# A hybrid decoder step: row turns moved off the DMA queues, and group 0 reordered

## The diff under test

TensorE turns the normed rows of groups 1 to 3 (four units per group, in the bank ring of the group before, with VectorE evicting and multiplying by `g_mix`), all key tiles and all B tiles. The MLP rows are stored in another column order, read back as rows, turned in 32x32 blocks by VectorE (`h2_turn`), stored, and loaded with the blocks in place (`load_h2`); `up` then reads 16 runs of 32 columns. The first loads all go through SyncE's queue in one order. The list of each engine in group 0 is rearranged: ScalarE's squares of group 1 stand later, the folds between other units, and the B branch of group 0 uses a ring of eight banks.

```diff
 # TensorE
+            def xt_next(g, t):
+                b, free = banks.one(("xt", g, t), S["hT"], xi(g, t))
+                for f in free:
+                    h.wait_ge(*f)
+                h.wait_ge(S["xn"], xni(g, t))
+                o = ps[:, b, :].bitcast(BF16).rearrange("p (k n) -> p k n", k=8)
+                for k in range(8):
+                    i = h.transpose(out=o[:, k, :], in_=xn[t % 2][:, k * 128:(k + 1) * 128], identity=ident_b)
+                i.then_inc(S["x_tr"], 1)
...
             def r_a(g, t):
-                if not by_dma(k):
-                    h.wait_ge(S["ktT"], kti(k) - 1)
-                    for n in range(4):
-                        i = h.transpose(out=psT[:, n, :], in_=kt[:, n, c:c + 128], identity=ident_b)
-                    i.then_inc(S["kt_tr"], 1)
+                h.wait_ge(S["ktT"], kti(k) - 1)
+                for n in range(4):
+                    i = h.transpose(out=psT[:, n, :], in_=kt[:, n, c:c + 128], identity=ident_b)
+                i.then_inc(S["kt_tr"], 1)
...
             def recurrence_and_a(g):
-                if g in (0, 3):
-                    r_p(4 * g)
+                r_p(4 * g)
...
                 ya_unit(g, 4)
+                if g < 3:
+                    xt_next(g + 1, 0)
                 ga_unit(g, 6)
...
-            meta_state()
-            banks.n = 4
-            recurrence_and_a(0)
+            banks.ring(4, 0)
+            first_recurrence_and_a()
+            banks.freed[4:] = [(S["ob"], obi(2)), (S["ob"], obi(3)), (S["Tst"], 5), (S["ktT"], kti(3))]
...
 # ScalarE, group 0
+                ga_ev(0, 0)
+                o_sq(0)
+                ktT_ev(1)
+                row_ev(0)
+                ga_ev(0, 1)
+                o_sq(1)
+                x_sq(1, 0)
+                ga_ev(0, 2)
...
-            h.dma_start(out=pk, in_=pack).then_inc(S["pk_in"], 16)
-            h.dma_start(out=xsp[0:16, :], in_=xs).then_inc(S["sp_in"], 16)
-            h.dma_start(out=xsp[16:32, :], in_=meta).then_inc(S["sp_in"], 16)
...
 # VectorE
-            def hT_scale(g, ks):
+            def h2_turn(g, t):
+                h.wait_ge(Shr[i], hri(g, t))
+                if t >= 2:
+                    h.wait_ge(Shb[i], hri(g, t - 2))
+                h.transpose(out=hblk[stage_of(g)][i][0:rows, :], in_=hrow[stage_of(g)][i][0:rows, :]).then_inc(S["hB"], 1)
...
                 norm1(k + 3)
+                if g < 3:
+                    hT_ev(g + 1, 0)
                 ya_ev(g, 5)
...
-                    n = m - (5 if g == 0 else 3)
-                    if g < 3 and n in (0, 1):
-                        hT_scale(g + 1, range(4 * n, 4 * n + 4))
+                    if g < 3 and m in (0, 4):
+                        hT_ev(g + 1, 2 + m // 4)
...
 # GpSimd
+            h.wait_ge(S["dlt"], 4)
+            for m in range(3):
                 pool_sums(0, m)
             sm(0)
+            pool_sums(0, 3)
...
-            load_wo()
             x_rs(1, 1)
...
             x_rs(1, 3)
+            load_wo()
...
 # SyncE
-                h.dma_start_transpose(out=hT[g % 2][:, :, 128 * t:128 * t + 128], in_=xn[t % 2]).then_inc(Sxt[t % 2], 16)
...
-                    h.dma_start_transpose(out=ktA[:, n], in_=kt[:, n, 32:544]).then_inc(S["kA_in"], 16)
...
-                h.dma_start_transpose(out=obT[:, :, 128 * (k % 4):128 * (k % 4) + 128], in_=ob[k % 2]).then_inc(Sob[k % 2], 16)
...
-                    h.dma_start_transpose(out=h2, in_=h2d[512 * g:512 * g + 512, :]).then_inc(Sh2l[g], 16)
...
+                h.dma_start(out=hrow[stage_of(g)][i][0:rows, :], in_=h2d[r0:r0 + rows, :]).then_inc(Shr[i], 16)
+                h.dma_start(out=h2t[r0:r0 + rows, :], in_=hblk[stage_of(g)][i][0:rows, :]).then_inc(Shb[i], 16)
+                src = h2t[512 * g:512 * g + 32 * n, :].rearrange("(a j) (r n) -> r j a n", a=n, r=4)
+                for r in range(4):
+                    h.dma_start(out=h2[hT_of(g)][lane(r), 0:n].rearrange("p a k n -> p a (k n)"), in_=src[r]).then_inc(Sh2l[g], 16)
...
-            for t in range(4):
-                load_n(0, t)
+            load_n(0, 0)
+            h.dma_start(out=pk, in_=pack).then_inc(S["pk_in"], 16)
+            load_n(0, 1)
+            h.dma_start(out=xsp[0:16, :], in_=xs).then_inc(S["sp_in"], 16)
+            h.dma_start(out=xsp[16:32, :], in_=meta).then_inc(S["sp_in"], 16)
+            load_n(0, 2)
+            load_n(0, 3)
```

More of the change, by code:

```diff
@@ L69, in __init__, with ring @@
         self.home = {}
+    def ring(self, n, at):
+        self.at = at
+        self.n = n
     def one(self, unit, sem, value):
@@ L133, in build_program @@
         Sy = [es.enter_context(nc.semaphore(f"y_out{i}")) for i in range(4)]
-        Sxt = [es.enter_context(nc.semaphore(f"xt_in{i}")) for i in range(2)]
+        Shr = [es.enter_context(nc.semaphore(f"hr_in{i}")) for i in range(2)]
+        Shb = [es.enter_context(nc.semaphore(f"hb_out{i}")) for i in range(2)]
         Ssl = [es.enter_context(nc.semaphore(f"s0_in{i}")) for i in range(4)]
@@ L162, in build_program @@
         wo = view(take(16384), 8192, BF16).rearrange("p (c n) -> p c n", c=8)
-        o_h = [take(8704), take(8448)]
+        o_h = [take(8704), take(8704)]
         hT = [view(o_h[0], 8 * 544, BF16).rearrange("p (k n) -> p k n", k=8), view(o_h[1], 8 * 528, BF16).rearrange("p (k n) -> p k n", k=8)]
@@ L274, in build_program @@
         gfin = view(o_S, 1024, F32)
-        h2 = view(o_h[0], 4096, BF16).rearrange("p (k n) -> p k n", k=8)
-        h23 = hT[1]
+        h2 = [view(o_h[i], 17 * 256, BF16).rearrange("p (a k n) -> p a k n", a=17, k=8) for i in range(2)]
+        hrow = [[view(o_h[i] + 2048 * j, 1024, BF16) for j in range(2)] for i in range(2)]
+        hblk = [[view(o_h[i] + 4096 + 2048 * j, 1024, BF16) for j in range(2)] for i in range(2)]
         WDN = ((0, 4), (4, 4), (8, 4), (12, 6), (18, 6), (24, 8))
@@ L333, in kti, with hbi, hri, hT_of @@
         def kti(k):
-            return k + 2 if k < 4 else k - 6
+            return k + 2
         def bti(k):
[L339 to L351, removed]
+            return k + 1
         def h2i(g, t):
             return 16 * (2 * g + t // 2 + 1)
+        def hbi(g, t):
+            return 4 * g + t + 1
+        def hri(g, t):
+            return 16 * (2 * g + t // 2 + 1)
+        def hT_of(g):
+            return 1 if g == 3 else 0
+        def stage_of(g):
+            return 1 if g else 0
         def xuse(kind, g):
@@ L433, in f_first @@
                     for m in range(4):
+                        if half == 0 and m == 1:
+                            xt(0, 2)
                         if half == 0 and m == 2:
+                            h.wait_ge(S["f2_in"], 16)
+                        if half == 0 and m == 3:
                             xt(0, 3)
-                            h.wait_ge(S["f2_in"], 16)
                         if half == 1 and m == 0:
@@ L707, in sample_rows, with first_recurrence_and_a @@
                 i.then_inc(S["sos_tr"], 1)
+            def first_recurrence_and_a():
+                og_unit(0, 0)
+                meta_state()
+                og_unit(0, 1)
+                r_a(0, 0)
+                og_unit(0, 2)
+                fold_wa(0)
+                og_unit(0, 3)
+                fold_wa(1)
+                og_unit(0, -1)
+                fold_wa(2)
+                r_o(0, 0)
+                fold_wa(3)
+                ga_unit(0, 0)
+                r_a(0, 1)
+                sample_pool()
+                rows_out(u_s, 0)
+                ga_unit(0, 1)
+                ya_unit(0, 0)
+                r_o(0, 1)
+                sample_pool_turned()
+                ga_unit(0, 2)
+                r_p(0)
+                r_a(0, 2)
+                ya_unit(0, 1)
+                ga_unit(0, 3)
+                r_o(0, 2)
+                ya_unit(0, 2)
+                ga_unit(0, 4)
+                r_p(1)
+                r_a(0, 3)
+                ya_unit(0, 3)
+                ga_unit(0, 5)
+                r_o(0, 3)
+                ya_unit(0, 4)
+                xt_next(1, 0)
+                ga_unit(0, 6)
+                r_p(2)
+                ya_unit(0, 5)
+                ga_unit(0, 7)
+                ya_unit(0, 6)
+                xt_next(1, 1)
             def recurrence_and_a(g):
@@ L806, in b_and_samples @@
                     yb_samples()
-            for t in (0, 1, -1, 2):
+            for t in (0, 1, -1):
                 xt(0, t)
@@ L818, in _ @@
             q_unit(0, 1)
+            q_unit(0, 2)
             meta_keys()
-            q_unit(0, 2)
             q_unit(0, 3)
-            meta_state()
-            banks.n = 4
-            recurrence_and_a(0)
+            banks.ring(4, 0)
+            first_recurrence_and_a()
+            banks.freed[4:] = [(S["ob"], obi(2)), (S["ob"], obi(3)), (S["Tst"], 5), (S["ktT"], kti(3))]
+            banks.ring(8, banks.at % 4)
             b_and_samples(0)
+            banks.ring(4, 0)
             for g in range(1, 4):
@@ L864, in up_unit @@
```

(158 more changed lines are left out.)

161 lines of the change are left out of this document (49 added, 112 removed).

## The computation

```python
h = rmsnorm(x) * g_mix
u, q, f, v, og, ga, gb = split(h @ w_in)      # 512,512,512,512,512,1024,1024 columns
# branch A: trailing means of u over 2/4/8/16 rows, a linear map per group, then w_a
ya = (pool_mix(u) @ w_pool * pool_scale) @ w_a
# branch B: gated recurrence of 4 heads (128 x 128 state), k = 1 - f, output norm, gate, w_b
S_t = diag(f_t) S_{t-1} + k_t (outer) v_t ;  o_t = S_t^T silu(q_t)
yb = (headnorm(o) * silu(og)) @ w_b
x = x + (sigmoid(ga) * ya + sigmoid(gb) * yb) @ w_out
h2 = rmsnorm(x) * g_mlp
x = x + relu(h2 @ w_up)**2 @ w_down            # 1024 -> 4096 -> 1024
y = rmsnorm(x) * g_final
```

## Where the time went without the edit

| what | value |
|---|---|
| time, median of 3 (lowest, highest) | 899.26 us (897.97, 899.41) |
| span of the profiled execution, slowest core | 900.3 us |
| spans of the eight cores | 893.2 to 900.3 us |
| TensorE (PE) busy | 856.2 us, 95% |
| VectorE (DVE) busy | 419.5 us, 47% |
| ScalarE (ACT) busy | 328.6 us, 36% |
| GpSimd (POOL) busy | 210.7 us, 23% |
| bytes moved by DMA | 97.74 MB |

### Its profile

One profiled execution on the slowest core, in us unless ns is written; L12 is line 12 of the kernel. 1 busy time (PEld: TensorE's weight loads), 2 busy tenths in 40 slices (PEclk: granted clock), 3 DMA queues, 4 the chain that ended last, 5 costly groups with the idle time before them and its releaser, 6 DMA issues.

```text
span 900.3 us, 14430 instructions; the slowest of 8 cores (893.2 to 900.3 us)
## 1 busy us (share of the span) xinstructions
PE 856.2 (95%) x4724; PEld 421.4 (47%) x4810; DVE 419.5 (47%) x703; ACT 328.6 (36%) x585; POOL 210.7 (23%) x285
## 2 busy tenths in 40 slices
PE   3987989999999999999999999999999999999997
PEld 2655644444444444454444444444444444444444
DVE  4775437585667658673554213442134321334232
ACT  3565426363545535442143302333023321233311
POOL 5163230654244541734300100001000010000200
PEclk9998999999999999999999999999999999999999
DMA  8999924546273734997799812102123001300011
GB/s 177 171 174 208 192 85 165 139 98 169 92 199 88 158 102 158 194 181 130 147 204 206 136 71 80 38 1 60 61 86 80 1 24 47 117 1 1 9 42 47
DMA packets 84692, 97.74 MB, mean 109 GB/s; under 512 B 39677, under 2 KB 56701, under 8 KB 84604
## 3 DMA queue, kind: packets, MB, share of 16 engines
q1 hardware_dynamic: 68988, 65.84, 26.0%
q0 software_dynamic: 15280, 30.41, 22.5%
q10 hardware_dynamic: 352, 0.56, 0.3%
HBM read 92.34 MB, written 26.11 MB: 132 GB/s over the span
## 4 chain that ended last, share of the span: by engine, by line
PE 85%; DMA 8%; DVE 2%; issue 2%; POOL 2%; ACT 0%; POOLq 0%; SPq 0%; DVEq 0%; another core or an unknown queue 0%; ACTq 0%
PE ps L865 24%; PE ps L927 23%; PE ps L420 14%; PE ps L557 6%; DMA arena<-w_in 5%; PE ps L478 5%; PE ps L501 3%; DMA arena<-xp 2%; PE ps L917 2%; PE ps L516 2%; PE ps L417 2%; PE ps L418 1%; DMA arena<-sth 1%; DVE arena L1394 1%; DVE arena L1532 1%
## 5 line engine op out<-in xcount | busy, mean ns | idle before, releaser
L865 PE MATMUL ps<-arena 128*128 128x512 bf16 x1003 | 220.7, 379 | 1.2 <-issue 0.2
L927 PE MATMUL ps<-arena 128*128 128x512 bf16 x940 | 207.0, 379 | 1.9 <-DMA arena<-w_down 0.7
L420 PE MATMUL ps<-arena 128*128 128x512 bf16 x658 | 154.6, 382 | 6.0 <-DVE arena L1532 3.0
L865 PEld LDWEIGHTS ps<-arena 128*128 128x128 bf16 x1024 | 100.0, 98 | 121.0 <-issue 0.9
L927 PEld LDWEIGHTS ps<-arena 128*128 128x128 bf16 x960 | 93.8, 98 | 114.5 <-issue 1.6
L1777 DVE TENSOR_TENSOR arena<-arena 128x512 bf16<-128x512 f32 x128 | 88.4, 692 | 120.2 <-ACT arena L1308 120.1
L1308 ACT ACTIVATE arena<-ps 128x512 f32<-128x512 f32 x128 | 76.4, 597 | 143.8 <-PE ps L865 137.0
L1903 POOL TENSOR_SCALAR arena<-arena 128x1 f32<-128x1 f32 (+2 forms) x67 | 15.2, 227 | 446.5 <-ACT arena L1321 405.7
L1321 ACT ACTIVATE arena<-arena 128x1024 bf16<-128x1024 f32 (+3 forms) x35 | 36.1, 1031 | 193.1 <-DVE arena L1804 172.9
L420 PEld LDWEIGHTS ps<-arena 128*128 128x128 bf16 x672 | 64.9, 98 | 82.8 <-issue 9.0
L1804 DVE SCALAR_TENSOR_TENSOR arena<-ps,arena 128x1024 f32<-128x1024 f32 x15 | 19.3, 1284 | 116.4 <-PE ps L927 116.3
(11 more groups left out here) (174 smaller groups left out, 865.3 us busy)
## 6 DMA issues: line engine op xcount, KB each, us to landing
arena<-xp SPq DMA_DIRECT2D x32, 512.0 KB, 5.0
arena<-w_in POOLq DMA_DIRECT2D x8, 1024.0 KB, 27.6
x1d<-arena SPq DMA_DIRECT2D x16, 512.0 KB, 4.1
arena<-w_up POOLq DMA_DIRECT2D x8, 1024.0 KB, 16.0
arena<-x1d SPq DMA_DIRECT2D x16, 512.0 KB, 4.7
y_p<-arena SPq DMA_DIRECT2D x15, 512.0 KB, 2.9
h2d<-arena SPq DMA_DIRECT2D x16, 256.0 KB, 2.7
arena<-sth SPq DMA_DIRECT2D x16, 256.0 KB, 4.1
```

Of the source, the lines that this page charges most:

```text
L420: i = h.matmul(ps[:, b, :], lhsT=w, rhs=H[:, k, 0:512], start=(k == 0), stop=(k == 7))
L865: i = h.matmul(ps[:, b, :], lhsT=W[:, k, c:c + 128], rhs=h23[:, k, 0:512] if g == 3 else h2[:, k, :], start=(k == 0), stop=(k == 7))
L927: i = h.matmul(ps[0:rows, b + half, :], lhsT=aT[:, f, 128 * t:128 * t + rows], rhs=wdn[f][:, half * 512:(half + 1) * 512], start=(f == 0), ...
```

## Timing with the edit

The edit cost 1.7% of the run time.

The changed kernel takes 914.81 us (913.61 to 915.55, 4 runs) against 899.34 us (897.97 to 899.44, 4 runs) before, a ratio of 1.0173 with a 95% interval of 1.0159 to 1.0188: 15.5 us slower.

What follows compares the result with a forecast made beforehand. TensorE was taken to bound the kernel wherever the change acts. About 16 us removed less 10.4 added (8.4 for turns, 2 for new waits) gave a gain of about 5.5 us: 893.5 us, range 885 to 904.

Steps and rivals of the forecast that it cites:

- one group ahead: MLP rows pass through VectorE and memory one group before they are needed, so the path stays hidden: zero added.
- what group 0 would give back: Most of TensorE's winnable idle time and half clock lies in group 0; about 16 us removed over all groups.
- ScalarE's stop of 4.6 us: TensorE's wait for the gated A branch, behind ScalarE's square of a group 1 row tile; 4.6 us removed.
- the way to the other side: Group 0 waits move to the next late weight block, half of 16 us stays, costs paid fully: 903 us; slower 0.23.
- 2 and 1.5 for the clock: Half rate after ScalarE's stop, about 2 us; clock recovery with gains and bank waits of groups 1 to 3, some 1.5.
- 2.3 for the gains: TensorE's waits for gains of the turned rows at the start of groups 1 to 3, 2.3 us, should mostly go.
- 2 for the ring: The wider bank ring in group 0 may give 2 us.
- 1 for the first loads: The new load order may save 1 us of TensorE's first wait of 14.3 us.
- The turns on TensorE: 152 added passes for row, key and B tiles, four in 0.22 us: 8.4 us added.
- The stretch of 60 us: A stretch placed in group 1, TensorE busy for 59.10 of 60 us, so work added there adds time.
- The waits for banks behind the B branch: TensorE's bank waits behind the B branch, 3.0 us, should mostly go.
- 2 for new waits: VectorE and ScalarE must empty the turns' banks in order, only four in groups 1 to 3: 2 us added.

## Review

### Why the prediction was wrong

The forecast was 893.5 us, by its sum a gain of about 5.5; measured were 914.81 us, a loss of 15.5.

**The main cause.** The path of the MLP rows of group 0 (stored, loaded, turned by VectorE, stored, loaded, given their gain) makes VectorE, whose list is worked in order, wait for transfers from memory while the `w_up` blocks fill the DMA engines. In group 3 it stood still for 12.4 us. The first 4.0 us only took the place of waits for GpSimd; in the last 8.4 us the gating of the queries, which TensorE needs next, stood behind the wait, and TensorE lost 7.0 us there and 2 us to half clock. With that path left out, the turns on TensorE kept, and two other late transfers mended (the sample group's pooling rows asked for one weight block earlier, the gain of the MLP rows of group 1 taken behind two tiles of the down product), group 3 took 69.4 us from its first key turns to the MLP on all cores, as before the change, instead of 79.0, and the kernel took 892.29 us (ratio 0.9926 to the kernel before). With the same two mended and the four turns on VectorE only moved behind the gating it took 902.17 us (ratio 1.0047), because VectorE then waited 4.0 us at the third tile and 8.3 us for the turned rows. So it is not the place of one turn but a path with two round trips through busy DMA queues, waited for by an engine whose next operations TensorE needs at once.

**The step that failed: "The MLP rows go through VectorE and memory one group ahead, which should stay hidden: zero".** The forecast put this path at nothing, with "one group ahead" as the only reason. It cost 9.6 us in group 3 by the medians of the cores, and in the first down product another 1.6: there VectorE waited 14.2 us for the turned rows of the next group before it emptied finished banks; with the gain moved behind two tiles that product took 55.2 us again. "One group ahead" says when rows are needed, not what stands behind them in the list that handles them.

**A second step failed by half: what group 0 would give back.** ScalarE's stop of 4.6 us was removed, as the forecast had it, but the load of the sample group's pooling rows had been moved one weight block later, and TensorE waited 6.7 us for it instead, at almost the same place, and paid for the lower clock again (0.75 granted in that stretch, 0.66 before). The forecast named such a wait as the way to the other side and put the time at 903 us, but took it to be for a weight block. With that one load put back the ratio fell from 1.0173 to 1.0074, about 8.9 us, and group 1 began at 114.7 us, 9.4 us earlier than in the kernel before (124.1). The 32 turns made in group 0 cost 1.7 us of it (group 1 began 1.7 us later when they were made twice), so about 11 us were won there. The forecast's terms up to the start of group 1 come to about 13: 4.6 for ScalarE's stop, 2 and 1.5 for the clock, 2.3 for the gains (one wait, at the start of group 1), 2 for the ring, 1 for the first loads.

**The turns on TensorE were rightly taken as added time, and a little dear.** 8.4 us were forecast, 55 ns for each of 152; making all of them twice cost 6.7 us, 44 ns each. The pace was right (56 ns from one turn to the next in the trace, 53 ns each by the time in group 0); in groups 1 and 2 a part of them fell into idle time of TensorE. The stretch of 60 us in which the forecast saw TensorE busy for 59.10 lies in group 2 and not in group 1, which changes nothing in the argument. The waits for banks behind the B branch, 3.0 us before, were 3.5 us in the changed kernel and 1.0 us in the run without the rows' path. In that run groups 1 and 2 take 0.9 and 1.5 us more than in the kernel before, while making their turns twice adds 2.7 and 2.6 us; that the waits saved pay for the rest is a reading of these numbers and was not tested.

**The rest of the sum came out near, in part by luck.** Without the rows' path and with the pooling rows early and the gain late, the kernel took 892.29 us against 899.56, ratio 0.9926: about 7 us less than before, where about 5.5 were forecast. Its terms missed in both directions: group 1 began 8.6 us earlier than before, 1.7 us of turns included, so that group 0 won about 10 us and not 13; groups 1 and 2 cost 2.4 us, where the forecast's terms for them come to about 5.6 (6.6 for 120 turns and 2 for new waits, less 3 for the bank waits). That run leaves the rows' work out, so it is a measure of the terms and not a kernel to be had. That a better order of VectorE's list would hide the path wholly was not tried.

The measured loss on the medians of the cores, then: group 0 gave only 0.8 us, because one late load took back what the new order had won; groups 1 and 2 cost 1.6 and 1.5 us for the turns less the waits saved; group 3 cost 9.6 us and the first down product 1.6. These come to 13.5 us; the other 2 us of the 15.5 are not placed. Group 3 now varies by 7.4 us from core to core (75.6 to 83.0) where it had been 69.4 on all, which may part the slowest core from the median; but in the two profiled executions the slowest core lost 13.2 us (900.3 to 913.5), no more than the median.

### What to carry to other kernels

Before a transfer is replaced by work on an engine, look at what stands behind that work in the engine's list, and at whether that is just in time: here the gating ended as TensorE asked for it, so that of a wait of 8.4 us put ahead of it 7.0 us reached TensorE, while 4.0 us that took the place of other waits cost next to nothing. Price a trip through memory by the traffic of its own stretch (12.0 us to load 256 KB beside the weight blocks), not by the median of the run (4.4 us). And when a stop is removed by reordering, check every other load whose trigger moved with it.

### What was unexpected in the hardware

A right-hand operand of `up` that lies in 16 runs of 32 columns instead of one run of 512 costs nothing here: an up and down pair takes 110.5 us either way. A turn more on TensorE cost 53 ns in group 0 and 44 ns in groups 1 and 2, at a pace of 56 ns in the trace. And the 7 us for which TensorE stood idle were followed by products at the lower clock (0.50 granted): sixteen of them took 5.67 instead of 3.62 us, so that a stop of 7.0 us cost about 9.
